# A second seven-product group in the first down pairs of a squared-ReLU MLP, with its weights rounded a group ahead

### What does this kernel compute?

```
hn = rms_norm(x); proj = hn @ w_in            # attention, Mamba-2 branch, gates
...
h = h + (g_attn * y_attn + g_ssm * y_ssm) @ w_out
u = rms_norm(h) @ w_up                        # (256, 2048) @ (2048, 8192)
h = h + square(relu(u)) @ w_down              # (256, 8192) @ (8192, 2048)
```

### What was edited?

`DOWN_SEVEN_FIRST` gains group 5, so each of the four pairs with `m % 4 == 2` has two seven-product groups, and the kernel 37 of them in place of 33. In those pairs the hi rounding of group 5's weights, the rounding of their sums and of the third input sums come one step earlier in ScalarE's order, ahead of the second `f_hi`; the remainder of the third input sums goes between two remainders of group 5's weights on VectorE; the second input sums are rounded at step 2; `u_sums` moves from step 5 to step 6. In every pair that follows an up pair, `r_halve(before, 0)` comes before group 2's rounding.

```diff
--- before.py
+++ after.py
@@ -64,7 +64,7 @@
 UP_SEVEN = (0, 3, 5)
 UP_SEVEN_LATE = (0, 3)
 DOWN_SEVEN = (0, 3, 5)
-DOWN_SEVEN_FIRST = (0,)
+DOWN_SEVEN_FIRST = (0, 5)
 UP_ORDER = (0, 1, 2, 3, 4, 5, 6, 7)
 UP_ORDER_LATE = (0, 1, 2, 3, 4, 5, 6, 7)
 DOWN_ORDER = (0, 1, 2, 3, 4, 5, 6, 7)
@@ -98,13 +98,14 @@
 
 
 H_SUMS = 1 if UP_SEVEN else 0
-SUMS_AT = (6, 5, 5, 6)
+SUMS_AT = (6, 5, 6, 6)
 SUMS_LATE = ((1, 6), (2, 3))
+ROUND_LATE = (2, 3)
 JOIN_FIRST = (2, 3)
 MADE_FIRST = ()
 FORMS_MADE = ((1, 4), (2, 1), (2, 3))
-FORMS_HI = ((1, 5), (2, 4), (2, 5))
-FORMS_LO = ((1, 6), (2, 5), (2, 6))
+FORMS_HI = ((1, 5), (2, 2), (2, 4))
+FORMS_LO = ((1, 6), (2, 2), (2, 4))
 JOIN_AT = {1: (3, 5), 2: (3, 4)}
 LOW_AT = {1: (4, 6), 2: (3, 4)}
 
@@ -1809,22 +1810,29 @@
                     elif (m or j) and nxt[0] < PAIRS:
                         if before is not None and (m % 4, j) == JOIN_FIRST:
                             f_hi(before, JOIN_AT[m % 4].index(j))
-                        mlp_hi(*nxt)
-                        roundings(*nxt)
+                        if before is not None and j == 1:
+                            r_halve(before, 0)
+                        if (m % 4, j - 1) != ROUND_LATE:
+                            mlp_hi(*nxt)
+                        if (m % 4, j) == ROUND_LATE:
+                            mlp_hi(*follow(m, j, 2))
+                            t_round(*follow(m, j, 2))
+                            f_sums_hi(m // 4, FORMS_HI.index((m % 4, j + 1)))
+                        else:
+                            roundings(*nxt)
                     if before is not None:
                         if j == 0:
                             if before:
                                 relu(before)
                             square(before, 0)
                         if j == 1:
-                            r_halve(before, 0)
                             square(before, 1)
                         if j == 2:
                             r_halve(before, 1)
                         if j in JOIN_AT[m % 4] and (m % 4, j) != JOIN_FIRST:
                             f_hi(before, JOIN_AT[m % 4].index(j))
                     for i, at_ in enumerate(FORMS_HI):
-                        if (m % 4, j) == at_:
+                        if (m % 4, j) == at_ and (m % 4, j - 1) != ROUND_LATE:
                             f_sums_hi(m // 4, i)
                     if m == 0 and j == 1:
                         h_hi()
@@ -2397,7 +2405,7 @@
                 V.tensor_scalar(hs2[:, :], hs2[:, :], 1.0 / D, EPS, ALU.mult, ALU.add).then_inc(hmean_step, 1)
 
 
-            def mlp_lo(m, j, only=None):
+            def mlp_lo(m, j, only=None, between=None):
                 seven_, what = quads(m)[j]
                 n = M0 + 2 * (QUADS * m + j)
                 src, hi, lo = raw4[(QUADS * m + j) % 3], whi4[n // 2 % 2], wlo4[n // 2 % 2]
@@ -2416,6 +2424,8 @@
                 for i, part in enumerate((slice(1, 3), slice(3, 4))):
                     dve.wait_ge(hi_ready, n + i + 1)
                     V.tensor_tensor(lo[:, part, :], src[:, part, :], fp(hi[:, part, :]), ALU.subtract).then_inc(lo_ready, 1)
+                    if i == 0 and between is not None:
+                        f_sums_lo(*between)
                 for i in range(2):
                     part = slice(2 * i, 2 * i + 2)
                     dve.wait_ge(t_hi, 2 * v + i + 1)
@@ -2570,7 +2580,10 @@
                             f_sums(m // 4, FORMS_MADE.index((k, j)))
                         if is_seven(*nxt) and not early(*nxt):
                             t_sums(*nxt)
-                        mlp_lo(*nxt)
+                        if (k, j - 1) == ROUND_LATE:
+                            mlp_lo(*nxt, between=(m // 4, FORMS_LO.index((k, j))))
+                        else:
+                            mlp_lo(*nxt)
                     if early(*follow(m, j, 2)) and (k, j) in SUMS_LATE:
                         t_sums(*follow(m, j, 2))
                     if m and k in LOW_AT and j in LOW_AT[k] and (k, j) != JOIN_FIRST:
@@ -2578,7 +2591,7 @@
                     if (k, j) in FORMS_MADE and (k, j) not in MADE_FIRST:
                         f_sums(m // 4, FORMS_MADE.index((k, j)))
                     for i, at_ in enumerate(FORMS_LO):
-                        if (k, j) == at_:
+                        if (k, j) == at_ and (k, j - 1) != ROUND_LATE:
                             f_sums_lo(m // 4, i)
                     if m and j == 1 and (m - 1) % 4 >= 2 and seven(m - 1):
                         h_from_sums(m - 1)
```

### What does the profiler show before the change?

The page is one execution under the profiler, slowest core; times in us unless marked ns, Lnnn a source line. Parts: engine busy times, 40 slices in busy tenths (PEclk is TensorE's granted clock), DMA queues, the critical chain, the costliest instruction groups (busy, mean ns, idle before and its releaser), DMA issues.

```text
span 1975.4 us, 25599 instructions
## 1 busy us (share of the span) xinstructions
PE 1968.7 (100%) x9007; PEld 1629.1 (82%) x9007; DVE 1488.0 (75%) x1769; ACT 1241.9 (63%) x1427; POOL 175.1 (9%) x179
## 2 busy tenths in 40 slices
PE   9999999999999999999999999999999999999999
PEld 8888888888887888888888888888888888888887
DVE  5777777767788767676665556577898799888878
ACT  6666666767776555655674444557757855865773
POOL 2110020112232111111000000000000000000000
PEclk9999999999999999999999999999999999999999
DMA  7787887789987666665895776777666866676765
GB/s 250 207 205 201 213 205 210 213 222 247 235 228 229 197 194 200 199 194 182 218 246 190 213 214 229 213 213 217 221 201 202 245 196 208 215 224 202 229 198 171
DMA packets 332193, 419.52 MB, mean 212 GB/s; under 512 B 147248, under 2 KB 147696, under 8 KB 331840
## 3 DMA queue, kind: packets, MB, share of 16 engines
q1 hardware_dynamic: 331184, 415.23, 72.4%
q10 hardware_dynamic: 448, 2.24, 0.3%
q0 software_dynamic: 464, 0.77, 0.2%
HBM read 382.46 MB, written 2.16 MB: 195 GB/s over the span
## 4 chain that ended last, share of the span: by engine, by line
PE 98%; DVE 1%; ACT 1%; issue 0%; DVEq 0%; ACTq 0%
PE ps L807 20%; PE ps L809 20%; PE ps L808 20%; PE ps L1104 11%; PE ps L1109 11%; PE ps L1105 11%; PE ps L986 1%; PE ps L755 1%; PE ps L973 0%; DVE wlo L2413 0%; PE ps L819 0%; PE ps L858 0%; PE ps L881 0%; PE ps L1007 0%; ACT whi L1229 0%
## 5 line engine op out<-in xcount | busy, mean ns | idle before, releaser
L1848 DVE TENSOR_TENSOR wlo<-raw,whi 128x1024 fp32r<-128x1024 f32 x450 | 569.4, 1272 | 328.5 <-ACT whi L1229 327.0
L1229 ACT ACTIVATE whi<-raw 128x1024 fp32r<-128x1024 f32 x450 | 473.2, 1057 | 323.3 <-PE ps L809 313.1
L807 PE MATMUL ps<-whi,xT_hi 128*128 128x512 f32 x1268 | 498.3, 393 | 0.0
L809 PE MATMUL ps<-whi,xT_lo 128*128 128x512 f32 x1268 | 493.8, 389 | 0.0
L808 PE MATMUL ps<-wlo,xT_hi 128*128 128x512 f32 x1268 | 493.5, 389 | 0.0
L809 PEld LDWEIGHTS ps<-whi,xT_lo 128*128 128x128 f32 x1268 | 238.0, 188 | 50.2
L807 PEld LDWEIGHTS ps<-whi,xT_hi 128*128 128x128 f32 x1268 | 238.1, 188 | 48.9 <-issue 1.4
L808 PEld LDWEIGHTS ps<-wlo,xT_hi 128*128 128x128 f32 x1268 | 238.2, 188 | 47.3
L1712 ACT ACTIVATE whi<-raw 128x1024 fp32r<-128x1024 f32 x187 | 192.8, 1054 | 102.5 <-PE ps L1109 98.3
L2413 DVE TENSOR_TENSOR wlo<-raw,whi 128x1024 fp32r<-128x1024 f32 x186 | 219.7, 1220 | 41.4 <-ACT whi L1712 41.1
L1104 PE MATMUL ps<-whi,fT_hi 128*128 128x512 f32 x416 | 162.0, 389 | 0.2 <-DVE h L2467 0.2
(11 more groups left out here) (358 smaller groups left out, 2874.3 us busy)
## 6 DMA issues: line engine op xcount, KB each, us to landing
raw<-in_w_in SPq DMA_DIRECT2D x319, 512.0 KB, 4.3
raw<-in_w_up SPq DMA_DIRECT2D x128, 512.0 KB, 4.3
raw<-in_w_down SPq DMA_DIRECT2D x128, 512.0 KB, 4.7
raw<-in_w_ssm_out SPq DMA_DIRECT2D x64, 512.0 KB, 4.2
raw<-in_w_attn_out SPq DMA_DIRECT2D x32, 512.0 KB, 3.7
raw<-in_w_out SPq DMA_DIRECT2D x32, 512.0 KB, 4.3
arow<-arows SPq DMA_DIRECT2D x16, 512.0 KB, 4.9
x_in<-in_x SPq DMA_DIRECT2D x4, 512.0 KB, 7.8
```

Of the source, the lines that this page charges most:

```text
L807: mm(dst, xh, whi[sl][:, kk, :], start=(s == 0 and kk == 0), stop=False)
L809: last = mm(dst, xl, whi[sl][:, kk, :], start=False, stop=(s == US - 1 and kk == UK - 1))
L1229: A(whi[s % SLOTS][:, :, :], raw[s % SLOTS][:, :, :], ACT.Copy).then_inc(hi_ready, 1)
L1848: V.tensor_tensor(wlo[s % SLOTS][:, :, :], raw[s % SLOTS][:, :, :], fp(whi[s % SLOTS][:, :, :]), ALU.subtract).then_inc(lo_ready, 1)
```

### How fast was the old version?

| | before |
|---|---|
| median of 3 runs | 1977.62 us |
| the profiled execution's own time | 1977.46 us |
| its span | 1975.4 us |
| TensorE matmul busy | 1968.7 us, 100% of the span |
| VectorE busy | 1488.0 us, 75% |
| ScalarE busy | 1241.9 us, 63% |
| granted TensorE clock | 0.999 |

### Faster or slower?

About level: a run takes 0.14% more time than it did.

| | before | after |
|---|---|---|
| median of 22 runs each | 1977.43 us | 1980.22 us (1979.06 to 1981.16) |
| ratio after/before | | 1.0014, 95% interval 1.0008 to 1.0020 |
| the profiled execution's own time | 1977.46 us | 1979.06 us |
| its span | 1975.4 us | 1977.0 us |

The kernel is 2.8 us slower. The profiled execution of after is the shortest of its 22 runs, so the trace shows a loss of 1.6 us in the span, less than the medians do.

What follows compares the result with a forecast made beforehand. TensorE was taken to bound the MLP. With 2.7 us of matmuls saved already counted, VectorE's chain ends four pairs 0.6 us later, up to 2.4 us lost; less than half taken gives 1978.5 us, range 1975.2 to 1981.2.

Steps and rivals of the forecast that it cites:

- The saving: TensorE's MLP matmuls: three fewer per seven-product group save 0.68 us, four new groups 2.7 us, at most 0.14%.
- The two places: TensorE in pair 10: about 0.6 us wait at group 5; banks added near 1764.4, needed at 1763.8.
- The sum: VectorE's work from group 4's remainders to the bank add: four pairs each 0.6 us later, up to 2.4 us lost.
- That discount: Less than half of the 2.4 us loss taken, since the chain is estimated and a few tenths less give some back.
- the listed terms: VectorE's estimated durations in pair 10, from weight sums (2.59 us) to the first bank add (1.2 us), ending near 1764.4.
- The undiscounted sum: VectorE's chain to the bank add with the full loss of up to 2.4 us over four pairs: 1980.0 us.
- ScalarE's reordering: ScalarE's order of roundings: only shifts work within its slack; the earlier halving lets transposes start sooner; no size given.
- The slower way: Late inputs or group 2's delayed rounding also hold TensorE, another 1 us each per such pair: 1983 us; slower 0.10.

### Why was the prediction right, and where it was small?

**The main cause.** The change turned one group of 24 matmuls into a seven-product group of 21 (group 5) in each of four pairs. It took 12 matmuls off TensorE (2.7 us) and put 4.0 us more of VectorE work into each of these pairs (busy 1503.9 in place of 1488.0 us), in a stretch where VectorE then has no idle time: 23 us from the sums of group 5's weights to the adding out of TensorE's result banks, which the next pair needs. TensorE stops twice on that chain in every such pair, 0.74 us at the start of group 5 and 0.52 us at the banks, 5.0 us in all. With VectorE's work cut by 2.1 us a pair (most of the remainders of group 7's weights left out) and group 5's input sums made earlier, the same seven-product groups took 2.32 us less than the kernel before (interval 0.6 to 4.2), where the change as made took 2.79 us more (1.6 to 4.0), each against the kernel before beside it. So the groups themselves pay, and VectorE's chain is what costs; that is shown.

**The saving.** The prediction put three matmuls at 0.68 us a group and 2.7 us in all, from the spacing of starts (0.227 us) and not from the 389 ns that each matmul is drawn long. With both stops gone the kernel ran 2.32 us below before, with an interval that holds the 2.7. The Trainium skill (Trainium Kernel Development and Optimization, Performance Expectations) calls matmul busy time a bad metric for how close a kernel is to roofline, because matmuls are pipelined. This trace agrees: the busy time is 99 to 100% of the span in both profiles, with 5 us of stops in one of them.

**The two places.** The prediction named both: a wait of about 0.6 us at group 5, for the remainder of its input sums, and the bank add late for the next pair. Measured were 0.66 to 0.68 us and 0.43 to 0.47 us, each with 0.08 us more on the matmul behind it. It also treated them as one chain, reckoned to the bank add: each pair to end 0.6 us later, with the 0.68 us saved in it already counted. The stops came to 1.26 us a pair, less 0.68: 0.58 us. Making the input sums earlier, with no less work for VectorE, shows why only the end of the chain counts: the first stop vanished, the second grew from 0.44 to 0.99 us, and the kernel took 3.04 us more than before, against 2.79 with the change as made.

**What was mis-sized.** The sum said 2.4 us lost, and then "I take less than half of the loss", on the ground that a few tenths less of an estimated chain give some back: 0.9 us lost, where 2.8 were measured. That discount had no row behind it: the durations of the chain came from the same engine doing the same operations a few microseconds later, and they repeat within hundredths. The chain did come out 0.2 us shorter than the sum (24.2 us in place of 24.4, and the listed terms add up to 24.5). But TensorE started again only 0.10 to 0.15 us after VectorE's instruction had ended, and lost 0.08 us more on the next matmul each time, which the sum left out; the errors cancelled.

**Where luck helped.** The undiscounted sum, 1977.62 + 2.4 = 1980.0, would have been 0.2 us off the median, and in part by luck. The kernel before already stopped 0.48 us at the banks of the last of the four pairs, which the sum, read from one pair, didn't count, and the traces hold a net loss of 1.8 us and not 2.4. The time was within 0.2% and inside the range all the same.

**ScalarE's reordering.** It was held to shift work within ScalarE's slack. In the run-up to the first stop ScalarE has none: it is busy without a pause for 16 us, up to the rounding of the first half of the new inputs, and the end of that rounding starts VectorE's chain. With the first halving put back behind group 2's rounding, that rounding came up to 0.14 us earlier in three of the four pairs and 0.26 us later in one, measured from the time when group 5 was due, and the stop at group 5 changed by as much within 0.01 us, to between 0.51 and 0.94 us. What the prediction's sum needed did hold: VectorE was free of group 4's remainders 4.74 us before TensorE wanted group 5 in the trace before, and 4.77 us in that after. It had not worked that out. The time with the halving put back, 2.13 us above before in place of 2.79, is not told apart from the change's own. The slower way that the prediction named, late inputs or group 2's rounding holding TensorE for another 1 us in each pair, did not come: the trace after has no stop there.

**Left open.** The profiled execution lost 1.6 us where the medians lost 2.8. That one execution is the shortest of its kernel's 22, and what the others lose beyond it isn't in a trace.

### What carries over to other kernels?

When a change trades matmuls for work on another engine, follow that engine from its last idle moment to the last point where TensorE needs the chain, with durations from the trace, and compare the end of that chain with TensorE's need. See too what ended that last idle moment: here it was ScalarE, without slack itself. As for busy time, an average of 76% says nothing about such a chain. A chain without idle time is a limit, so its sum isn't to be discounted without a row that says so. And of two stops on one chain, taking away the first only moves the wait to the second: it is the chain that has to get shorter. Moving some of its work to an engine that has time was not tried here.

### What did the runs show of the hardware that was not expected?

After each stop the second matmul also started late: its start came 0.31 us after the first's in place of 0.227, so every stop cost about 0.08 us more than the wait itself, 8 times in the changed kernel. And the kernel before took 1977.43 us beside the result and 1979.08 us beside the experiments, with ranges that don't overlap (1976.82 to 1978.06 and 1978.25 to 1980.14). That difference is more than half as large as the effect that was measured, so only the kernel before from the same set of runs is a yardstick. Whether another chip was the reason isn't shown.
